# The first expert matrix of a mixture-of-experts layer in two DMAs with 32 KB runs instead of four with 16 KB runs

### What is the reference?

```python
def expert_block(args):
    tok_b, gate_b, e = args
    xb = x_pad[tok_b]
    h = xb @ w1[e] + b1[e]                 # w1[e]: 1024 x 2048
    y = clamped_swiglu(h) @ w2[e] + b2[e]  # w2[e]: 1024 x 1024
    return y * gate_b[:, None].astype(y.dtype)
```

### What was edited?

The first matrix is loaded in two DMAs of 4 MB per expert. Each partition receives four neighbouring rows of the matrix, 32 KB in one run; before, four DMAs of 2 MB gave it two rows, 16 KB, each. The waits and signals follow the number of loads: TensorE waits for data at k = 0 and 4 (before at 0, 2, 4, 6) and gives parts free after k = 3 and at the end (before after 1, 3, 5 and at the end). Two of the three signals that let the first expert's loads start within the mixing part are gone; the one after the last projection, `rg`, is left.

```diff
-W1_LOADS, W1_ROWS = 4, 2
+W1_LOADS, W1_ROWS = 2, 4
 W2_LOADS, W2_ROWS = 2, 4
...
             project("rv")
-            pe.wait_ge(psum_full, full("fv1"))
-            pe.sem_inc(w1_used, 1)
             for g, (t, s, h0) in enumerate(PT_GROUPS):
...
                 ins.then_inc(psum_full, 1)
 
-            pe.wait_ge(psum_full, full("rg1"))
-            pe.sem_inc(w1_used, 1)
```

### Where does the old version spend its time?

One profiled execution on the slowest core, in us unless ns is written; L12 is line 12 of the kernel. 1 busy time (PEld: TensorE's weight loads), 2 busy tenths in 40 slices (PEclk: granted clock), 3 DMA queues, 4 the chain that ended last, 5 costly groups with the idle time before them and its releaser, 6 DMA issues.

```text
span 1123.7 us, 14668 instructions
## 1 busy us (share of the span) xinstructions
PE 1024.3 (91%) x5968; PEld 399.3 (36%) x5968; DVE 282.2 (25%) x546; ACT 171.2 (15%) x295; POOL 33.6 (3%) x33
## 2 busy tenths in 40 slices
PE   8999988999999999999999999999999999999995
PEld 4455534333333333333333333333333333333331
DVE  3341455222222222222212222222222211111223
ACT  2231103111111111111111111101111111101111
POOL 1110330000000000000000000000000000000000
PEclk9999989999999999999999999999999999999998
DMA  9923544999999999999999999999999999999993
GB/s 344 356 86 98 195 156 159 405 430 428 428 429 428 429 429 429 429 426 429 429 429 429 429 428 428 429 429 429 429 428 427 429 429 429 428 428 429 428 429 152
DMA packets 40476, 428.01 MB, mean 381 GB/s; under 512 B 5968, under 2 KB 6288, under 8 KB 15664
## 3 DMA queue, kind: packets, MB, share of 16 engines
q1 hardware_dynamic: 39440, 425.12, 90.2%
q0 software_dynamic: 864, 2.65, 0.9%
q10 hardware_dynamic: 160, 0.07, 0.0%
HBM read 426.35 MB, written 1.05 MB: 380 GB/s over the span
## 4 chain that ended last, share of the span: by engine, by line
DMA 50%; PE 43%; DVE 4%; ACT 1%; issue 1%; SPq 0%; DVEq 0%; ACTq 0%
DMA ring<-in_w_exp_in 50%; PE psum L744 19%; PE psum L494 9%; PE psum L788 6%; PE psum L722 3%; PE psum L622 1%; PE psum L713 1%; PE psum L479 1%; PE psum L552 1%; ACT arena L816 1%; PE psum L775 1%; DVE arena L1114 1%; DVE arena L1256 1%; DVE arena L1252 1%; DVE arena L1250 1%
## 5 line engine op out<-in xcount | busy, mean ns | idle before, releaser
L744 PE MATMUL psum<-ring,arena 128*64 128x512 f32 x2048 | 470.7, 597 | 28.4 <-DMA ring<-in_w_exp_in 27.6
L744 PEld LDWEIGHTS psum<-ring,arena 128*64 128x64 f32 x2048 | 137.1, 136 | 308.3 <-issue 236.5
L788 PE MATMUL psum<-ring,arena 128*64 128x512 f32 x1024 | 226.8, 595 | 15.0 <-ACT arena L816 15.0
L1219 DVE TENSOR_TENSOR acc<-acc,psum 128x1024 f32<-128x1024 f32 x66 | 80.2, 1217 | 442.5 <-PE psum L722 442.5
L788 PEld LDWEIGHTS psum<-ring,arena 128*64 128x64 f32 x1024 | 70.7, 137 | 150.5 <-issue 127.9
L816 ACT ACTIVATE arena<-psum 128x512 f32<-128x512 f32 (+2 forms) x142 | 73.6, 543 | 300.3 <-PE psum L788 221.2
L944 ACT ACTIVATE arena<-arena 128x512 f32<-128x512 f32 x32 | 20.2, 630 | 516.1 <-DVE arena L1248 516.1
L494 PE MATMUL psum<-ring,arena 128*128 128x512 f32 x224 | 97.9, 595 | 0.0
L1248 DVE TENSOR_SCALAR arena<-psum 128x512 f32<-128x512 f32 x32 | 22.1, 692 | 280.0 <-PE psum L744 280.0
L722 PE MATMUL psum<-arena 64*128 64x512 f32 x264 | 74.2, 640 | 0.7 <-ACT arena L816 0.7
L494 PEld LDWEIGHTS psum<-ring,arena 128*128 128x128 f32 x224 | 42.2, 191 | 51.1 <-issue 50.9
(11 more groups left out here) (185 smaller groups left out, 351.2 us busy)
## 6 DMA issues: line engine op xcount, KB each, us to landing
ring<-in_w_exp_in SPq DMA_DIRECT2D x128, 2048.0 KB, 25.1
ring<-in_w_exp_out SPq DMA_DIRECT2D x64, 2048.0 KB, 22.7
ring<-in_w_in SPq DMA_DIRECT2D x6, 2048.0 KB, 15.4
ring<-in_w_out SPq DMA_DIRECT2D x2, 2048.0 KB, 11.8
ring<-in_w_in SPq DMA_DIRECT2D x4, 512.0 KB, 7.1
const<-in_table SPq DMA_DIRECT2D x1, 1073.0 KB, 14.2
acc<-in_x SPq DMA_DIRECT2D x2, 512.0 KB, 3.9
out<-arena SPq DMA_DIRECT2D x4, 256.0 KB, 2.1
```

The costliest lines, as they stand in the source:

```text
L744: ins = mm(psum[half * 64:half * 64 + 64, H0 + n, :], xT[:, k, :], w1[:, k, cols], start=(k == 0), stop=(k == KC - 1))
L788: ins = mm(psum[half * 64:half * 64 + 64, Y, :], lhs, w2[:, k, half * NW:(half + 1) * NW], start=False, stop=(k == KC - 1))
L1219: v.tensor_tensor(acc[:, t, :], acc[:, t, :], psum[:, at:at + 2, :].rearrange("p b n -> p (b n)"), ALU.add).then_inc(comb_added, 1)
```

### What were the times without the change?

| | before |
|---|---|
| median of 3 executions | 1127.4 us (1125.88 to 1129.81) |
| profiled execution: time, span | 1125.61 us, 1123.7 us |
| PE matmul busy | 1024.3 us (91%) |
| DVE, ACT busy | 282.2 us, 171.2 us |
| moved by DMA | 428.01 MB in 40476 packets, mean 381 GB/s |
| first matrix: DMAs, size, median issue to landing | 128, 2048 KB, 25.1 us |
| second matrix: DMAs, size, median issue to landing | 64, 2048 KB, 22.7 us |
| chain that ended last | 50% DMA `ring<-in_w_exp_in`, 43% PE |

### Faster or slower?

Run time stayed within half a per cent, down by 0.31%.

The changed kernel takes 1123.33 us (median of 7 executions, 1122.13 to 1126.03) against 1127.27 us (1125.43 to 1129.81) of the kernel before. The ratio is 0.9969, with a 95% interval from 0.9955 to 0.9982. It was timed once more beside the experiments: 1122.85 us against 1127.27 us, 0.9962 (0.9952 to 0.9973). The change makes the kernel about 4 us (0.3 to 0.4%) faster.

The account below looks back on a forecast made before the run. The prediction took DMA bandwidth to bound the expert loop. It summed 1127.4 us + 3.4 (stream start) + 4.4 (stream end) - 3.0 (longer runs) to about 1132 us, range 1124 to 1138 us.

Parts of the forecast that it names:

- The loop is bound by DMA bandwidth: Expert loop: DMA engines full at 429 GB/s, about 29.3 us per expert against 27.80 us for TensorE when it never waits.
- Coarser parts: Both ends of the expert weight stream: the 4 MB loads cost 3.4 us at the start, 4.4 us at the end.
- The forecast's delay there: Start of the stream: first refill issued after k = 3, not k = 1, about 4.7 us later, counted as 3.4 us.
- Longer runs: Expert stream: 32 KB runs reach 432 to 433 GB/s, saving up to 5 us, taken as 3 us.
- the stream was to cost 4.8 us: Whole expert stream: 3.4 us and 4.4 us lost, 3.0 us saved by the higher rate.
- The later loads within the mixing part should cost nothing: Mixing part: first expert's weights, issued later, still arrive before the loop needs them, so 0 us.
- The strongest way to the other side: First matrix's loads: fewer runs and DMAs raise rate 2%, giving 12 us against 8, about 1123 us; chance of faster 0.12.

Follow-up runs that it names:

- second profile: The changed kernel run again without any edit, to profile another execution: 1122.85 us against 1127.27 us for the kernel before.

### Why was the prediction wrong?

**What made the kernel faster: GpSimd no longer holds VectorE up in the mixing part.** In the kernel before, a 6.0 us GpSimd operation on the biases began at 144.90 us, and VectorE's instruction for the retention norm's variances, 4 elements per partition, took 5.08 us instead of 0.17 us beside it. TensorE waited 5.6 us for the normed values, and the 24 matmuls behind that wait took 12.51 us instead of 10.30 us, with a granted clock of 0.66 of 2.4 GHz on average from 150 to 160 us. In the changed kernel the operation begins 5.6 us later; what is left of the meeting costs VectorE 2.0 us on one later operation. Holding GpSimd back by one wait in the kernel before, with all DMAs left alone, gave 1116.80 us against 1127.66 us. The Trainium skill, SBUF — State Buffer, "Who interferes with whom", says that the two engines share a port pair, which VectorE needs in its modes with two ports (a `tensor_scalar` can enter them) or for two inputs from SBUF, and that the one that comes second then blocks fully until the first is done. The traces agree: the held instruction, a `tensor_scalar`, ended at 150.92 us and the GpSimd operation at 150.90 us.

**What moved GpSimd: the order in which loads were issued within a microsecond.** The change took away two of TensorE's signals to the queue of the weights, with the effect that the last 4 MB of the first expert's first matrix are issued at 128.78 us, 0.1 us ahead of GpSimd's loads of the norm gains, and no more at 130.00 us, 1.0 us behind them. Behind the weights these 512 KB loads took 14.8 and 17.0 us to land, ahead of them 4.6 and 7.0 us; the bias copy that GpSimd waits for took 14.6 us instead of 8.9 us. The same timing of the signals in the kernel before, with its four loads and 16 KB runs, gave 1119.27 us against 1127.66 us. Issuing the changed kernel's second half 2.7 us behind the small loads instead gave 1130.36 us, and the hold-up was back. The Trainium skill, DMA: Bandwidth & Descriptors, "Issuing engines are not separate DMA queues", says that DMAs of all issuing engines run on the same 16 DMA engines and interleave. The landing times agree, though they show more than interleaving: who was there first counted for 10 us of landing time.

The move of the loads gained 8.4 us, the larger loads with their longer runs took some 4 us of it back in the expert loop, and about 4 us remain.

Point by point:

- **The loop is bound by DMA bandwidth: right.** The cycle of an expert was 29.37 us before and 29.22 us after, TensorE's own 27.8 to 28.0 us, and TensorE waited 27.2 us in all for the first matrix.
- **Coarser parts cost 3.4 us at the start and 4.4 us at the end of the stream, 7.8 us: right in sum, the split a little off.** With 16 KB runs in both and the mixing part alike, two loads of 4 MB made the stretch from the loop's start to the end of the last expert 7.1 us longer than four of 2 MB (932.5 against 925.4 us; the medians, 1126.32 and 1119.27 us, differ by 7.05 us). The end cost 4.7 us there: 9.8 us more to wait, and 19.6 instead of 24.7 us left; in the changed kernel 19.8 us were left, so 4.9 us. That leaves some 2.4 us for the start. The forecast's delay there, a chunk of 1.9 us, the combine of 1.1 us and another 1.9 us, adds up to 4.9 us and not to the 4.7 us written; the first of these chunks is a third of 5.15 us, so 1.7 us, and with it 4.7 us is right.
- **Longer runs give back 3 us: right.** With two loads of 4 MB, 32 KB runs took 0.15 us per expert off the cycle (29.36 to 29.21 us) and shortened the same stretch by about 4 us (932.5 to 928.4, 928.5 and 928.7 us; 930.2 us in the first profile). By the medians, each against the kernel before timed beside it, they gave 2.6 to 3.1 us.
- **Net, the stream was to cost 4.8 us: it cost 4.2 us**, 1121.04 us against 1116.80 us with GpSimd held back in both.
- **"The later loads within the mixing part should cost nothing": this is the step that failed.** It asked only whether the weights would still arrive in time, which they did, and not what else the traffic touches. The term was put at nothing. With this move of the loads alone, four loads and 16 KB runs kept, the kernel before took 1119.27 us, 8.4 us less than its 1127.66 us. Put in for the nothing, this term turns the forecast's 4.8 us slower into 3.6 us faster; 3.9 and 4.4 us were measured. In the profiles, the mixing part became 6.6 us shorter (48.3 to 41.6 us, from VectorE's last instruction for the retention's gate to the start of the expert loop, in the changed kernel's second profile) and the loop 3.8 us longer (924.9 to 928.7 us), which is some 2.8 us faster. The missing 1 to 2 us are about what the profiled execution before, 1125.61 us, lies below the medians of that kernel, 1127.27 and 1127.66 us; executions of one kernel differ by 4 us.
- **The description of the signals, given with the change, was wrong.** It said that the signal behind the last projection (`rg`) is left. The one that is left stands ahead of that projection, and the second half of the first matrix waits for the projection's product alone. Read rightly, this shows that the last weights would no more wait for TensorE to pass the forgetting attention's product with its values, and would be released by the same product as GpSimd's loads. That they go out 0.1 us ahead of these was measured.
- **The strongest way to the other side named the wrong cause.** It had the runs' rate rise by 2% for the first matrix. The rate rose from 428 or 429 to 431 GB/s in the whole stream, and the cycle shortened by 0.5%. Its time, about 1123 us, was met by luck: what it put on the rate came from the mixing part.

### What carries over to other kernels?

When a change moves a large transfer in time, look at every small transfer that is issued within a microsecond of it, and at the compute that waits for these, before calling the move free. A short VectorE instruction that takes microseconds in the profile, and ends with a GpSimd operation, may be time to be had by one wait on GpSimd, where other engines wait for it: 10.9 us here, more than twice what the change of the loads brought. In a stream bound by DMA bandwidth, coarser parts cost at both of its ends what they delay, here 7 us, and longer runs have to earn that back; going from 16 to 32 KB they gave 3 to 4 us and did not.

### What did the runs show of the hardware?

- 16 KB runs went at 428 to 429 GB/s and 32 KB runs, for two thirds of the bytes, at 430 to 431 GB/s. A 32 KB run stayed one packet: 40476 packets became 31260, 9216 fewer, which is the 8192 runs saved (32 experts x 256) and 16 packets for each of the 64 DMAs saved. The kernel with 4 MB loads and 16 KB runs had 39452, so 1024 fewer for the DMAs alone.
- A load of 512 KB on GpSimd's queue landed in 4.2 to 7.0 us if issued 0.4 us or more ahead of 4 MB of weights, and in 12.4 to 17.0 us if issued 0.04 to 0.7 us behind them, with 16 KB runs as well as with 32 KB ones.
- The gather's 48 matmuls took 1.72 us where their bf16 weights are read four elements apart and 1.51 us where they are read two apart, with 4 MB loads in both, and their weight loads 118 instead of 98 ns. This sits behind the wait for the second half and adds 0.2 us per expert to TensorE's own time, which the DMA-bound cycle hides except at the end.
